# Feed-forward weight casts as steps of their own, places of its own for the sample, and a new order table in a streaming encoder layer on 8 cores

## The diff under test

Casts become letters of their own (`x`, 16 of them) in the table, each with its own semaphore, and a weight chunk waits for its own cast alone. The sample's queries move from `qlatT[0]`/`qrT[0]` into a free part of `KT`/`krT`; its transposed cache takes two places of 8 blocks there in place of three. Normed outputs of the sample have semaphores of their own. The list `GROUPS` allows another order of attention groups, but gives the same one as before (sample streams 0 to 3, prompt blocks 0 to 15), and the mix order is the same. The letters of the whole table are planned anew. Counted in the letters ahead of them: before, the first `w` stands behind 113 `f`, 96 `a`, 53 `b`, 32 `m`; after, behind 110 `f`, 105 `a`, 60 `b`, 32 `m` and 9 `x`. After, the casts stand behind 48, 66, 81, 83, 100, 105, 107, 110, 110, 112 and more `f`, the last one behind 34 `w`. Before, casts 0 to 7 hang on the sample's attention (the first 77 `f` steps or so), 8 to 15 on `a` steps 72 to 110. The seventeenth weight chunk, and so down-projection, begins at the 17th `w`.

```diff
-SBASE = [NSU * _s for _s in range(5)]
+NCAST = 16
+GROUPS = [("s", st) if kind == "s" else ("p", st) for kind, st in (("s", 0), ("s", 1), ("s", 2), ("s", 3), ("p", 0), ("p", 1), ("p", 2))]
+GROUPS += [("p", p) for p in range(3, NOWN)]
+SAMPLE_AT = 0
+MIX_OF = list(range(SAMPLE_AT)) + [SAMPLE] + list(range(SAMPLE_AT, NOWN))
...
+def score_place(n):
+
+    return 16 + 8 * (n % 2)
...
+        "x": iter([(cast, (i,)) for i in range(NCAST)]),
...
+    t.qlatT_s = t.KT[:, 1024:2048].rearrange("p (h t) -> p h t", h=8)
+    t.qrT_s = t.krT[:, 1024:2048].rearrange("p (h t) -> p h t", h=8)
...
+    t.olatT_s = t.olatT
+    t.y_lruT_s = t.y_lruT[1]
...
     def kt_copy(q, i):
         act.wait_ge(s["s_vt"], i + 1)
+        if q == 3:
+            act.wait_ge(s["s_S"], END["s", 3])
...
-        if q >= 2:
-            act.wait_ge(s["s_S"], UBASE[q - 2])
-        act.copy(t.qlatT[q % 2][:, 4 * hh:4 * hh + 4, :], ...
+        if q >= 3:
+            act.wait_ge(s["s_S"], END["p", q - 3])
+        act.copy((t.qlatT[q % 2] if q else t.qlatT_s)[:, 4 * hh:4 * hh + 4, :], ...
...
-        dve.wait_ge(s["d_x1r"], 16 * (m + 1))
+        dve.wait_ge(s[f"d_x1r{m % 4}"], 16 * (m // 4 + 1))
...
     def cast(n):
 
-        pool.dma_start(out=t.wff_bf[2 * n:2 * n + 2], in_=t.w_ffn[2 * n:2 * n + 2]).then_inc(s["d_wup" if n < 8 else "d_wdn"], 16)
+        pool.dma_start(out=t.wff_bf[2 * n:2 * n + 2], in_=t.w_ffn[2 * n:2 * n + 2]).then_inc(s[f"d_cast{n}"], 16)
 
     def front(k, q):
-        if q in (1, 2) and k % 5 == 2 and k < 20:
-            cast(4 * q + 4 + k // 5)
+        pass
...
             if n + 3 < 16:
                 cache_load(n + 3)
-            if n % 2:
-                cast(n // 2)
...
     def w_load(c):
 
-        if c == 0:
-            sp.wait_ge(s["d_wup"], 16 * 8)
-        if c == NUP:
-            sp.wait_ge(s["d_wdn"], 16 * 8)
+        if c < 32 and c % 2 == 0:
+            sp.wait_ge(s[f"d_cast{c // 2}"], 16)
```

More of the change, by code:

```diff
@@ L43 @@
 NSU = NB // 2 + 1
-SBASE = [NSU * _s for _s in range(5)]
-UBASE = [SBASE[4]]
-for _p in range(NOWN):
-    UBASE.append(UBASE[-1] + 4 * _p + 4)
+NCAST = 16
[3 more added lines that the diff above has]
+MIX_OF = list(range(SAMPLE_AT)) + [SAMPLE] + list(range(SAMPLE_AT, NOWN))
+MIX_AT = {q: m for m, q in enumerate(MIX_OF)}
 def blocks_of(q):
@@ L62, in quarter_place, with sample_blocks, attention_steps @@
     return 8 + 8 * (n % 3)
-def sample_blocks(st, i):
-    return [quarter_place(4 * st + i // 4) + 2 * (i % 4) + e for e in range(2)] if i < NSU - 1 else [NB]
-def sample_steps():
+def score_place(n):
+    return 16 + 8 * (n % 2)
+def sample_blocks(st, i, place):
+    return [place(4 * st + i // 4) + 2 * (i % 4) + e for e in range(2)] if i < NSU - 1 else [NB]
+def attention_steps():
     out = [("k", 0, 0)]
-    for st in range(4):
+    for kind, g in GROUPS:
+        if kind == "p":
+            out += [("p", g, i) for i in range(4 * g + 6)]
+            continue
@@ L74, in sample_steps @@
         for i in range(NSU):
-            out.append(("u", st, i))
-            n = 4 * st + i // 4 + 1
+            out.append(("u", g, i))
+            n = 4 * g + i // 4 + 1
             if i % 4 == 1 and n < 16:
                 out.append(("k", n // 4, n % 4))
-        out += [("d", st, NSU), ("d", st, NSU + 1), ("n", st, 0), ("t", st, 0)]
+        out += [("d", g, NSU), ("d", g, NSU + 1), ("n", g, 0), ("t", g, 0)]
     return out
-SAMPLE_STEPS = sample_steps()
+STEPS = attention_steps()
+FIRST, END, PAIRS_BEFORE, SAMPLES_BEFORE = {}, {}, {}, {}
@@ L86 @@
+_n = 0
+for _i, (_kind, _g) in enumerate(GROUPS):
+    FIRST[_kind, _g] = _n
+    _n += NSU if _kind == "s" else 4 * _g + 4
+    END[_kind, _g] = _n
+    PAIRS_BEFORE[_kind, _g] = sum(kind == "p" for kind, _ in GROUPS[:_i])
+    SAMPLES_BEFORE[_kind, _g] = sum(kind == "s" for kind, _ in GROUPS[:_i])
+UNITS = _n
 SUSE = {}
 SFREE = []
[L88 to L91, removed]
+for _t, _g, _i in STEPS:
+    if _t == "u" or _t == "p" and _i < 4 * _g + 4:
+        _u = FIRST["s" if _t == "u" else "p", _g] + _i
+        SUSE["u", _u] = len(SFREE)
+        SFREE.append(("s_P", _u + 1))
@@ L92 @@
     elif _t == "k":
-        SUSE["k", _st, _i] = len(SFREE)
-        SFREE.append(("s_ktc", 4 * _st + _i + 1))
-        SFREE.append(("s_krtc", 4 * _st + _i + 1))
+        SUSE["k", _g, _i] = len(SFREE)
+        SFREE.append(("s_ktc", 4 * _g + _i + 1))
+        SFREE.append(("s_krtc", 4 * _g + _i + 1))
     elif _t == "t":
[L97 to L101, removed]
@@ L104 @@
-PLAN = (
[L105 to L131, removed]
@@ new lines @@
+        SUSE["t", _g] = len(SFREE)
+        SFREE.append(("s_olats", _g + 1))
+PLAN = (
+    "aaaaaaaaaaaaaaaaaaaaafaafffffffafbfafffabbbabbabfacffffbffafaafcfbfbaf",
+    "ffccfaffffaabaaabfbcbaffafafbfcaabaababaafaffbffbbfffbfafbbxfbf",
+    "ffafbaffacfbaaffafbffaabfbfaabaabaabfbbaffxffafaffaaabaffbfbabaf",
+    "ffffbbbaffaxaffaaxafbffffbafcfabafffafffafafmbaff",
+    "mamxfbbmmmfbfmbmmbfmmmfxaf",
+    "ammaammammafmxmmfammambmbaffmmamaabxbbmxmbbmbmabaaaawbfaabwbfxbbfafabfwbf",
+    "aawaawmambaabmxwfbmafmmwafmmwmfmfwbaxbbwbbmwbabbmawabfaaaawfbafxfbbbfbawffwaaff",
+    "mbwaaaamaamwmmmwxaabmwwmmwawaawmbwmwmmfmfbfbxbfwfwwbfbfwawabfbawbmwmaawwxfaabfawwwbbwafabwaawfawwbabfwwambwwwmawmmfwwwwf"
+    "afwafabaf",
+    "mfwffwbfbbwbffwfafwfbbwmffawmbfmwfmmabffwmmammwffabwafbmaawaaawfaaabfawbfaf",
+    "wbawmwbmbwawbamwawawaaambwawmwwafmmmfwmwmfmwawmbmmmwwmfwwmwbwfbwwbffwwwwfbbfmmawbwwwafawwmfmafwwbffaaffawabbfafwaaffbbba"
+    "fwfafwaabwffbwaaf",
+    "wbammafmwmbffwmfwfafmwfmmfmwaffwfmfwfabfmwbffwbwfbaafwwbbbmfbbwwfaabwawfaaawafbwwfawbfaawababfmwmaabffwaabwffaamf",
+    "wfamfmmwawmmawffawwmmwfwmmffmwffbbffmmmbwfmfmbwbwwwfafbbwbwafafamwwmfwfwffbffabaffaabwffabawbfbaaafwbfaawbffwaabff",
+    "wmaafwffwfmfmfmfmwafafmabmmbmmfwffbbffwbffwffwffmbwfbfwfafbawffwbmaaawwabmamabffwawbffmfawfmafbabwaafbwfwbawafawbaafawf",
+    "bfwfmmwffmbfmfmfamfawmmfmfawmwfwfamfbfbwbwfwwwbffwwbbwfawmwfwfbwbfmfwaaafwfmbmwmaaawfabfwbffwafafwaffaffawbbbbffwaaffbwa"
+    "affaafwf",
+    "ffwmffmmmfabfwffmafafwmmmfammfwffbbffwafbfwfbmfbwffbawfaafbwfmfmwmfaffawffawfbwffaambmffbaawawabfbfbwfaaffabfafwbffaaf",
+    "wmfbfmwffmffmmmffwfaammmwffmabwffmmwffwwmffbwwwwmbffbwffbbffwffbwfafbwffmwbbwffmaaaffabwbfwfaaaffwbawafaafwbfaawffbaaffw"
+    "bawafwfaffawff",
+    "ffwmafmmwmffaammbfwbfmmfmafawffwfmafafafbbwbffwfbfbwffwmffwffbwmmfbawffbwffwffwffawffwwabfafbaaawbbwfbawaffbawffawbffafb"
+    "afwffaafmmmbafwfwwff",
+    "fwwafwmfmmmaffmfmafwffmmfmfwawmffmaafafwffmbffbbwwwwfwmfbfwwbbwffwwfwfwbfmbfbmwffmwwaffwwffawafafawfafaffffaaffbwbffwffb"
+    "abffawffbaffbawfabafwbff",
+    "amffwffmwaffwffwfafmfwfmfmfwfmfbbfwfbfawfbfbabwwffwaffbaffwbfwbfwbafbfmffmwffmwfmfwwbaaffawaawffmaawfwbmmffaffawffbwaaff"
+    "maafbfaffwffwafwffmfwfmf",
+    "mmfwwfmwmwmffwmmwmwmffmmmwmfwmwwwmfmwwwbfbwffwffffffwffffbbwffwffwffwbffwffwfbwfbfwffwffbwfbfwffwffbwbffwwfwffwfbwffwbwb"
+    "wffwwbfwwwwffffbffffffbf",
+    "mwmmmmmwmwmwwwwwmwwwwmmmwwwmwmmwmwwwwwwwwwwwwwwwwwwwwwwwwwwwwwwwwwwwwwwwwwwwwwwwwwwwwwww",
@@ L132, with run_program @@
 )
-def run_program(start, comb, fg, fg_sample, front, lru, mix, ff):
+def run_program(start, comb, cast, fg, front, lru, mix, ff):
     start()
@@ L138, in run_program @@
         "c": iter([(comb, (i,)) for i in range(NCOMB)]),
-        "f": iter([(fg_sample, step) for step in SAMPLE_STEPS] + [(fg, (i, p)) for p in range(NOWN) for i in range(4 * p + 6)]),
+        "x": iter([(cast, (i,)) for i in range(NCAST)]),
+        "f": iter([(fg, step) for step in STEPS]),
         "a": iter([(front, (i, q)) for q in range(SAMPLE, NOWN) for i in range(NA)]),
@@ L320, in declare @@
     t.oln = nc.alloc_sbuf_tensor_at("oln", [128, 8, 128], BF16, offset=oln_off)
+    t.oln_s = t.oln[:, 0:2, :]
     s0 = sb_ptr[0]
@@ L383 @@
 ]
-SEMS += [f"d_wt{n}" for n in range(NTAIL)]
+SEMS += [f"d_wt{n}" for n in range(NTAIL)] + [f"d_cast{n}" for n in range(NCAST)]
 def build_nc():
@@ L559, in out_tr @@
     def out_tr(m):
-        _, mb = take(0, "s_olat", m + 4)
-        pe.wait_ge(s["s_on"], m + 4)
+        p = MIX_OF[m]
+        _, mb = take(0, "s_olat", p + 1)
+        pe.wait_ge(s["s_on"], p + 1)
         for h in range(8):
@@ L566, in v_mm @@
     def v_mm(m):
-        pe.wait_ge(s["s_olat"], m + 4)
+        p = MIX_OF[m]
+        olatT = t.olatT_s if p == SAMPLE else t.olatT
+        if p == SAMPLE:
+            pe.wait_ge(s["s_olats"], 4)
+        else:
+            pe.wait_ge(s["s_olat"], p + 1)
         take(0, "s_omla", m + 1)
@@ L576, in mix_mm @@
     def mix_mm(m):
-        pe.wait_ge(s["s_y"], m + 1)
+        p = MIX_OF[m]
+        y_lruT = t.y_lruT_s if p == SAMPLE else t.y_lruT[p % 2]
+        pe.wait_ge(s["s_y"], 1 if p == SAMPLE else p + 2)
         pe.wait_ge(s["s_omla"], m + 1)
@@ L639, in mix @@
     def mix(k, j):
-        if k == 2 and j:
+        if k == 2 and MIX_OF[j] != SAMPLE:
             out_tr(j)
@@ L647, in mix, with fg_pair @@
             mix_tr(j)
-    def fg(i, p):
```

(91 more changed lines are left out.)

34 lines of the change are left out of this document (18 added, 16 removed).

## The program it belongs to

```python
def trunk_layer(x, pos, ckv_past, krope_past, h0, conv0, lw):
    xn = rms_norm(x, g_pre_mix)
    x_lru, gate, c_q, c_kv, k_r = split(einsum('btd,dc->btc', xn, w_in))
    xc, conv_new = causal_conv(x_lru, conv0, conv_w, conv_b)
    h, h_last = rglru(xc, h0, w_a, b_a, w_i, b_i, lam)
    y_lru = h * gelu(gate)
    q = einsum('btr,rhe->bthe', rms_norm(c_q, g_q), w_uq)
    q_lat = einsum('bthn,rhn->bthr', q_nope, w_uk)
    ckv_new = rms_norm(c_kv, g_kv); krope_new = apply_rope(k_r, cos, sin)
    if ckv_past is None:
        o_lat = mla_prompt(q_lat, q_rope, ckv_new, krope_new)   # chunk-causal
    else:                                                       # the sample: 4096 cached frames
        o_lat = mla_attend(q_lat, q_rope, concat(ckv_past, ckv_new),
                           concat(krope_past, krope_new), None)
    o_mla = einsum('bthr,rhv->bthv', o_lat, w_uv)
    x = x + rms_norm(einsum('btc,cd->btd', concat(y_lru, o_mla), w_out), g_post_mix)
    hid = relu(einsum('btd,df->btf', rms_norm(x, g_pre_mlp), w_up))      # 1024 -> 4096
    x = x + rms_norm(einsum('btf,fd->btd', square(hid), w_down), g_post_mlp)
    return x, ckv_new, krope_new, h_last, conv_new
```

## Where the time went without the edit

| what | value |
|---|---|
| median time | 1426.95 us |
| profiled execution, its own time | 1424.1 us |
| its span, slowest core (core 6) | 1422.5 us |
| spans of the 8 cores | 1409.1 to 1422.5 us |
| PE / PEld / ACT / DVE / POOL busy | 1231.0 / 963.7 / 855.1 / 649.8 / 238.5 us |
| DMA queues, share of 16 engines' span | hardware 48.0%, software (GpSimd's) 13.9% |
| first feed-forward matmuls on the chain of waits | at 283.72 us |
| engine share of the chain that ended last | PE 72%, DMA 14%, issue 4% |

### Profiler output for the unedited kernel

The page is one execution under the profiler, slowest core; times in us unless marked ns, Lnnn a source line. Parts: engine busy times, 40 slices in busy tenths (PEclk is TensorE's granted clock), DMA queues, the critical chain, the costliest instruction groups (busy, mean ns, idle before and its releaser), DMA issues.

```text
span 1422.5 us, 34725 instructions; the slowest of 8 cores (1409.1 to 1422.5 us)
## 1 busy us (share of the span) xinstructions
PE 1231.0 (87%) x11548; PEld 963.7 (68%) x11700; DVE 649.8 (46%) x1302; ACT 855.1 (60%) x1830; POOL 238.5 (17%) x251
## 2 busy tenths in 40 slices
PE   2555777266999999999999999999999999999976
PEld 1444555155778777777878787867777777777756
DVE  3424256135576476546535645354445514271132
ACT  3344675253666766667667866687677757756522
POOL 3120220032003102300320022002210111003103
PEclk9977889699999999999999999999999999999998
DMA  8999699988746645554554455444463434438795
GB/s 207 167 111 163 77 107 141 143 188 185 213 151 193 211 130 168 165 184 135 159 176 139 143 162 181 132 124 135 148 182 100 138 120 120 125 122 263 225 275 197
DMA packets 100089, 227.77 MB, mean 160 GB/s; under 512 B 40656, under 2 KB 47440, under 8 KB 99920
## 3 DMA queue, kind: packets, MB, share of 16 engines
q1 hardware_dynamic: 75056, 203.36, 48.0%
q0 software_dynamic: 24864, 22.20, 13.9%
HBM read 235.99 MB, written 28.52 MB: 186 GB/s over the span
## 4 chain that ended last, share of the span: by engine, by line
PE 72%; DMA 14%; issue 4%; ACT 4%; DVE 4%; SPq 0%; ACTq 0%; DVEq 0%; POOL 0%; POOLq 0%
PE bank L777 15%; PE bank L758 15%; PE bank L664 9%; PE bank L679 8%; PE bank L663 5%; DMA wr<-wff_bf 5%; PE bankM L508 4%; DMA x<-xp_all 3%; DMA V<-cckv 2%; PE bankM L521 2%; PE bankM L586 2%; PE bankM L584 2%; DMA stg_in<-w_in 2%; DMA stg_in<-w_out 2%; PE bankM L543 1%
## 5 line engine op out<-in xcount | busy, mean ns | idle before, releaser
L1001 ACT ACTIVATE PT<-bank 128x512 bf16<-128x512 f32 x576 | 336.2, 595 | 120.9 <-PE bank L664 72.1
L758 PE MATMUL bank<-xn2T,wr 128*128 128x256 bf16 x2048 | 248.4, 275 | 23.1 <-DMA wr<-wff_bf 19.1
L1496 POOL TENSOR_TENSOR hid<-rl 128x512 bf16<-128x512 f32 (+1 forms) x144 | 158.1, 1099 | 638.4 <-ACT rl L1040 575.9
L777 PE MATMUL bank<-wr,hid 128*128 128x256 bf16 x2072 | 253.1, 273 | 8.2 <-DMA wr<-wff_bf 8.2
L679 PEld LDWEIGHTS bank<-V,PT 128*128 128x128 bf16 x2176 | 167.2, 98 | 119.7 <-issue 3.0
L758 PEld LDWEIGHTS bank<-xn2T,wr 128*128 128x128 bf16 x2048 | 197.0, 99 | 50.9 <-issue 25.4
L777 PEld LDWEIGHTS bank<-wr,hid 128*128 128x128 bf16 x2072 | 196.8, 98 | 33.6 <-issue 10.3
L664 PE MATMUL bank<-qrT,krT 128*128 128x512 bf16 x543 | 206.7, 381 | 10.8 <-ACT PT L1001 1.8
L679 PE MATMUL bank<-V,PT 128*128 128x129 bf16 x2176 | 210.8, 221 | 0.5 <-ACT PT L1001 0.4
L663 PE MATMUL bank<-qlatT,KT 128*128 128x512 bf16 x400 | 152.0, 380 | 26.1 <-ACT PT L1001 23.6
L1040 ACT ACTIVATE rl<-bank 128x512 f32<-128x512 f32 x128 | 76.4, 597 | 135.9 <-PE bank L758 135.7
(11 more groups left out here) (188 smaller groups left out, 1770.9 us busy)
## 6 DMA issues: line engine op xcount, KB each, us to landing
wr<-wff_bf SPq DMA_DIRECT2D x259, 512.0 KB, 4.1
x_in<-xp_all SPq DMA_DIRECT2D x33, 512.0 KB, 4.7
wff_bf<-w_ffn POOLq DMA_DIRECT2D x16, 1024.0 KB, 19.1
wt<-wff_bf SPq DMA_DIRECT2D x29, 512.0 KB, 10.5
x<-xp_all SPq DMA_DIRECT2D x16, 512.0 KB, 4.7
y_own<-ff_sb SPq DMA_DIRECT2D x16, 512.0 KB, 3.2
stg_in<-w_in SPq DMA_DIRECT2D x8, 720.0 KB, 5.7
V<-cckv POOLq DMA_DIRECT2D x16, 256.0 KB, 9.8
```

The costliest lines, as they stand in the source:

```text
L758: ins = pe.matmul(out[:, f2 * n:(f2 + 1) * n], w[:, ch, f2 * 128:(f2 + 1) * 128], t.xn2T[:, ch, 0:n], start=ch == 0, stop=ch == 7)
L777: ins = pe.matmul(out[:, tt * 256:(tt + 1) * 256], t.hid[:, fc, tt * 128:(tt + 1) * 128], w[:, fc % 8, :], start=fc == 0 and tt == 0, stop ...
L1001: act.activation(t.PT[u % 3][:, 0:n], src, AF.Exp, scale=ATTN_SCALE).then_inc(s["s_P"], 1)
L1496: pool.tensor_tensor(t.hid[:, 2 * i:2 * i + 2, 0:n], r, r, ALU.mult).then_inc(s["s_hid"], 1)
```

## Timing with the edit

Faster: a run takes 1.0% less time than it did.

The changed kernel takes 1411.58 us in the median of 4 runs, against 1427.28 us for the kernel before. The ratio is 0.9895, with a 95% interval from 0.9863 to 0.9927, so the kernel is about 15 us (1.1%) faster, and the interval reaches from 10 to 20 us. Slow executions (1522.11 and 1496.39 us here) count in the medians but not in the ratios.

What follows compares the result with a forecast made beforehand. TensorE was taken to bound the kernel from about 400 us, full DMA engines before; minus 28 (reload), 0 to minus 15 (weights), minus 5 (sample), plus 10 to 15 (new waits) left about minus 27: 1400 us, range 1372 to 1424.

Steps and rivals of the forecast that it cites:

- The stage: From about 400 us on TensorE bounds the kernel; the change acts before that, where the DMA engines are nearly full.
- The reload of x: In the chain of waits, the 36.38 us reload of x for the residual should shrink to some 8 us: minus 28.
- The sample's stretch: The sample's attention has less company and reaches the first mix earlier, mostly the same wait seen twice: minus 5 us.
- The weight waits: Feed-forward weight waits of 14.07 and 21.81 us stay nearly whole, as casts run beside the first tile: 0 to minus 15.
- new waits: Casts still need their DMA time before the first tile ends: plus 10 to 15 us.
- The strongest way to the other side: Late casts stall the first tile's ring at each chunk, weight waits come three times: about 1440 us; slower given 0.13.
- That the casts were spread, and this alone would pay: No byte is removed; casts are spread, the others running while the first tile computes: about minus 27 us in all.
- The counts: 4 instead of about 9 casts ahead of the first mix, 9 instead of 16 ahead of the first feed-forward step.
- The places for the sample: The sample's new places take nothing off the chain, as the order of groups is the same.

## Looking back

### Why the prediction was right or wrong

The forecast was 1400 us, 27 us faster, with a range from 1372 to 1424; the measured ratio of 0.9895 makes it 15 us. The direction was right, the size was a little over half.

The main cause of the measured outcome: the DMAs that cast the feed-forward weights cost the kernel 43 us where they stood, mostly beside the sample's attention, and 32 us when they are spread from there through the first feed-forward tile together with an order of the other work that leaves more to do inside that tile. This is shown by taking 15 of the 16 casts out under each order (ratios 0.9695 and 0.9672) beside the orders with all their casts (0.9997 and 0.9895). The intervals leave some 8 us either way on the difference of 11 us. A second measurement agrees: on one chip, the changed kernel with only the first chunk's wait put back took 0.9902 of the time before, and the new code with the old table 0.9997. The order of the other work is worth about 3 us of its own.

- **The stage.** The forecast said that TensorE bounds the kernel from about 400 us on and that the change acts before. That holds: by 450 us the changed kernel had made 2847 weight loads of TensorE instead of 2721, and the rest ran at 0.108 us for each in both.
- **The reload of x: minus 28 us forecast.** It was 17 (36.4 to 19.2 us in the chain), on the path as said. The size was off: four casts were still issued together at 194.6 us, ahead of the reload at 210 us, where seven were issued from 202 to 222 us before, ahead of the reload at 240. That the casts hold it is shown: with 15 of the 16 left out, the same reload lands in 5.2 us in the old order and 3.8 us in the new one.
- **The sample's stretch: minus 5 us forecast.** This term was mis-sized most in the other direction. The reload began 29.5 us earlier, at 210.1 instead of 239.6 us, so that is what the stretch ahead of it gave. The first square of the feed-forward part came 41.5 us earlier: these 29.5 us and the reload's 17, less 5 us between the reload and the square. TensorE was busy 105.4 us instead of 89.4 between 60 and 200 us. The new order itself is a part of it, as without 15 of the casts the square came at 244.1 us in the new order and at 253.5 in the old one. With all its casts the changed kernel has it at 245.4 us, so what its casts still cost falls almost wholly behind that point.
- **The weight waits: minus 0 to 15 us, with plus 10 to 15 of new waits forecast.** This is the term that ate the gain. The chain of the changed kernel holds 81.1 us of them instead of 42.2, which is 39 us more, and the first tile lasts 170 us instead of 126. Of the 41.5 us by which the tile starts earlier nothing is left at its end (414.9 against 413.0 us); what is left is the other work done meanwhile. On another chip the same order, with only the first chunk's wait put back, had TensorE itself wait 20.7 us for weights, against 38.2 us in the changed kernel's profile, so one core's number is a rough one here.
- **The strongest way to the other side.** Late casts stalling the first tile was the right rival, and it comes true under another table. With the casts late in the old order the kernel took 1.0070 of the time before; with the last seven issued in one row right ahead of the first tile in the new order it took 1.0041.
- **That the casts were spread, and this alone would pay.** This step of the argument failed: it treated the new order of the rest as a detail. With the casts' new places and the old order the kernel is 10 us slower than before. With the new order and early casts, matched to the old places, it takes 0.9975 of the time before, hardly less. Both are needed: late casts cost 10 us in the old order and give back 11 in the new one.
- **The counts.** The forecast said 4 instead of about 9 casts ahead of the first mix, and 9 instead of 16 ahead of the first feed-forward step. Counted again, before the change it was 7 and 13. The last three casts stood in the first tile before as well, which makes the change smaller than it was taken for. Also, the first eight casts hung on attention steps up to the 97th and not the 77th, and no cast was issued between 223 and 293 us: of the 11 that the forecast put into the stretch from 250 to 300 us, all were issued before it, seven of them from 202 to 222 us.
- **The places for the sample.** The forecast that they take nothing off the chain held: with the old table, the new code gave a ratio of 0.9997.

What is argued and not isolated is how the new order covers the late casts. Its first tile has 128 steps of attention, front and recurrence between its own where the old has 105. Up to the 32nd of the tile's 51 steps, and with the output projection, there are 129 steps of other work where the old order has 78. TensorE waits 41.1 us for weights in the old order with late casts, against 20.7 in the new one, both from 60 to 450 us on one chip. No run moved that work alone.

The reload of 512 KB took 36.38 us with 11 casts issued in the 120 us ahead of it, and 5.2 us in the old order with 15 of the 16 casts left out. By which way the casts hold it, the rows don't say. The Trainium skill, page "DMA: Bandwidth & Descriptors", section "SWDGE vs HWDGE vs iDMA", states that inside each DMA engine the queues fed by GpSimd and those fed by SyncE are different ones and the engine goes round between them. By that a transfer of SyncE shares the engines with the casts and is slowed by them; the trace agrees in that it is slowed, and no run here shows the turns themselves.

### What to carry to other kernels

Price a bulk of background transfers by leaving it out under each order of work, before moving it: here that split a change of 15 us into 3 us of order and 11 us of transfers. Moving the bulk to a later stage paid here only together with an order that put more other work between that stage's waits (in the old order it cost 10 us), and only when spread: with the last seven casts in one row the kernel was 21 us slower. And when requests hang on steps of another kind of work, a new order of that work moves and bunches them, which cost 9 us here. Give them places of their own, as the change does.

### What was not expected of the hardware

The DMA engines were about as full before 450 us with the change (0.82) as without (0.85), and moved the same 157 GB/s. Yet a cast, which by an estimate from the queue's share with and without 15 of them (14.0% of 1413.5 us and 4.9% of 1369.1 us) keeps all 16 engines busy for about 8.7 us, costs the kernel between 2.1 us (late, in the new order) and 3.6 us (late, in the old one). The price depends on where the cast stands and on the order around it, at the same bytes.

TensorE's granted clock was low where the engine waited. In the changed kernel it was 0.80 from 200 to 250 us, with the engine busy 31.30 of 50 us, and 0.96 in the next 50, with 39.05 us busy; from 300 to 400 us it fell to 0.83, with 67.30 of 100 us busy. The levels between which it switches are 1.2 and 2.4 GHz, so 0.83 is a stretch spent partly at the lower one. That a wait for a DMA so costs twice, as idle time and then in the matmuls behind it, is read from these stretches and was not isolated.
